# Compressing cached keys and values: a different split into three products, and another share of the page requests

**Profiler page.** One profiled execution on the slowest core, in us unless ns is written; L12 is line 12 of the kernel. 1 busy time (PEld: TensorE's weight loads), 2 busy tenths in 40 slices (PEclk: granted clock), 3 DMA queues, 4 the chain that ended last, 5 costly groups with the idle time before them and its releaser, 6 DMA issues. The chain is left out here.

```text
span 3235.4 us, 59729 instructions
## 1 busy us (share of the span) xinstructions
PE 2771.9 (86%) x20509; PEld 1815.5 (56%) x20509; DVE 1770.2 (55%) x4174; ACT 834.2 (26%) x2116; POOL 838.2 (26%) x1030
## 2 busy tenths in 40 slices
PE   7899997888886899986667868899898869999977
PEld 3344456677775666654445534666565646666633
DVE  3433237888884666553445565544376645555523
ACT  1000000000003666551223311100155524444311
POOL 0000007787780000002056533000111113333200
PEclk9999997888998899986878878999899979999989
DMA  4465585545542332235689764443322139999552
GB/s 171 162 207 179 187 293 160 154 143 151 153 131 65 93 84 72 80 81 163 228 283 303 254 226 153 154 153 111 91 63 83 31 94 379 340 368 349 212 223 78
DMA packets 339173, 558.69 MB, mean 173 GB/s; under 512 B 81230, under 2 KB 221556, under 8 KB 335289
## 3 DMA queue, kind: packets, MB, share of 16 engines
q1 hardware_dynamic: 231928, 323.17, 30.7%
q0 software_dynamic: 58208, 184.82, 17.3%
q10 hardware_dynamic: 48740, 46.89, 4.4%
HBM read 492.93 MB, written 118.25 MB: 189 GB/s over the span
## 5 line engine op out<-in xcount | busy, mean ns | idle before, releaser
L1491 POOL DMA_INDIRECT cmp_pairs<-in_cache_nsa,early_rows x320 | 384.5, 1201 | 325.0 <-POOLq L147 227.7
L1534 PE MATMUL PS<-cmp_xd,early 128*128 128x256 f32 (+1 forms) x1088 | 273.5, 412 | 0.0
L1565 DVE STREAM_TRANSPOSE cmp_xT<-cmp_pairs 128x2048 f32<-128x2048 f32 x65 | 236.8, 3677 | 56.8 <-DMA cmp_pairs<-in_cache_nsa,early_rows 51.5
L1534 PEld LDWEIGHTS PS<-cmp_xd,early 128*128 128x128 f32 x1088 | 225.6, 217 | 32.1 <-issue 0.2
L2239 POOL DMA_DIRECT2D s_fox_kv<-in_cache_fox x256 | 137.7, 538 | 259.4 <-PE PS L2523 201.8
L1237 DVE CUSTOM_DVE_ANT_0 pa_S<-PS,pa_tb 128x128 f32<-128x128 f32 (+3 forms) x352 | 134.4, 420 | 88.4 <-PE PS L1111 40.2
L1333 ACT ACTIVATE pa_S<-pa_S,pa_st 128x63 f32<-128x63 f32 (+8 forms) x288 | 156.0, 545 | 29.3 <-DVE pa_st L1260 29.1
L2239 POOL DMA_DIRECT2D s_sel_kv<-in_cache_nsa x256 | 137.6, 537 | 92.5 <-issue 75.5
L2488 PE MATMUL PS<-ident,s_fox_kv 128*128 128x128 f32 x1024 | 139.6, 281 | 5.9 <-DMA s_fox_kv<-in_cache_fox 3.0
L1534 PE MATMUL PS<-cmp_xT,cmp_w_sum 128*128 128x256 f32 (+1 forms) x544 | 125.9, 388 | 13.6 <-DVE cmp_xT L1565 13.6
L2438 DVE COPY s_fox_kT<-PS 128x512 f32<-128x512 f32 x128 | 88.5, 691 | 88.6 <-PE PS L2488 88.6
(11 more groups left out here) (539 smaller groups left out, 5610.3 us busy)
## 6 DMA issues: line engine op xcount, KB each, us to landing
s_fox_kv<-in_cache_fox POOLq DMA_DIRECT2D x256, 256.0 KB, 6.5
s_fox_kv<-in_cache_fox SPq DMA_DIRECT2D x256, 256.0 KB, 7.1
s_sel_kv<-in_cache_nsa POOLq DMA_DIRECT2D x256, 128.0 KB, 4.9
s_sel_kv<-in_cache_nsa SPq DMA_DIRECT2D x256, 128.0 KB, 4.7
out_dil_sample<-in_cache_dil_w SPq DMA_DIRECT2D x8, 4088.0 KB
cmp_pairs<-in_cache_nsa SPq DMA_DIRECT2D x512, 32.0 KB
HE<-even_o ACTq DMA_DIRECT2D x56, 256.0 KB
HO<-odd_o ACTq DMA_DIRECT2D x56, 184.0 KB
```

What stands on the lines that cost most here:

```text
L1491: nc.gpsimd.indirect_dma_start(pairs[:, x, y], None, halves_of, bass.IndirectOffsetOnAxis(E.early_rows[:, at:at + 1], 0)).then_inc(gathere ...
L1534: last = nc.tensor.matmul(dst, weight, src, start=(l == 0), stop=(l == 7))
L1565: V.transpose(dst, pairs[:, n % SLOTS]).then_inc(turned, 1)
```

**Old kernel.**

- time before, median of three: 3239.73 us (3233.68 to 3248.22)
- profiled execution: 3237.07 us, span 3235.4 us
- busy over the span: PE 2771.9, DVE 1770.2, ACT 834.2, POOL 838.2 us
- granted TensorE clock, mean: 0.913
- 320 gathers of the stage (L1491): 494.2 to 976.7 us (first and last start)
- 512 requests of SyncE (L1455): 501.1 to 946.8 us (first and last start)

**Computes.**

```python
def nsa_compress(rows, pe, w1, w2):
    B, L, G, D = rows.shape
    r = CMP_LEN // CMP_STRIDE
    n_chunk = L // CMP_STRIDE
    n_cmp = n_chunk - r + 1
    ch = rows[:, :n_chunk * CMP_STRIDE].reshape(B, n_chunk, CMP_STRIDE, G, D)
    blk = jnp.concatenate([ch[:, j:j + n_cmp] for j in range(r)], axis=2)
    blk = blk + pe[:, None, :].astype(blk.dtype)
    flat = jnp.swapaxes(blk, 2, 3).reshape(B, n_cmp, G, CMP_LEN * D)
    return jax.nn.silu(flat @ w1) @ w2
```

**Patch.** The three products become Ao, Be and (A+B)(e+o). The block that starts odd is the first plus the second, one chunk on; the block that starts even is the third minus the first two of the same pair. VectorE forms one sum for keys and one for values of each unit, and joins in two operations in place of one. The third product alone waits for the sum. SyncE requests three pages of a round, with its twelve page numbers for a unit loaded in two loads of six (before: one load of eight); ScalarE requests none. The slots go from six to eight. The products have other PSUM banks, and the embedding is put beside the chunks themselves.

```diff
--- before.py
+++ after.py
@@ -1387,8 +1387,8 @@
 
 
 
-    SLOTS = 6
-    BY_POOL, BY_SP, BY_ACT = (0, 1, 2, 3, 4), (5, 6), (7,)
+    SLOTS = 8
+    SHARES = ((range(0, 5), range(5, 8)), (range(0, 5), range(5, 8)))
 
     units = [(None, 0, 1, 32)] + [(b, h, 4, 128) for b in range(DEC_BATCH) for h in range(2)]
     NU = len(units)
@@ -1396,8 +1396,9 @@
     rounds_of = lambda u: units[u][2] if u < NU else 0
     first_group = [sum(x[2] for x in units[:u]) for u in range(NU + 1)]
     source = [(u, q) for u in range(NU) for q in range(units[u][2])]
-    n_gather = [0 if units[u][0] is None else len(BY_POOL) for u, q in source]
-    n_direct = [4 if units[u][0] is None else 4 * len(BY_SP) + 4 * len(BY_ACT) for u, q in source]
+    by_pool, by_sp = (lambda q, k=k: SHARES[q % 2][k] for k in range(2))
+    n_gather = [0 if units[u][0] is None else len(by_pool(q)) for u, q in source]
+    n_direct = [4 if units[u][0] is None else 4 * len(by_sp(q)) for u, q in source]
     landed = lambda v, n: 16 * sum(v[x] for x in range(n + 1) if x % SLOTS == n % SLOTS)
     ODD, EVEN = 0, 1
...
         xT = sb("xT", [128, 2, 8, 8, 128])
-        xd = sb("xd", [128, 2, 2, 4, 4, 128])
+        xs = sb("xs", [128, 2, 4, 4, 128])
...
-        def difference(x, w, l):
-            return xd[:, x % 2, w].rearrange("p (g f) c n -> p g f c n", g=2)[:, :, l % 2, l // 2]
-
-        def pages_by_register(eng, u, mine):
+        def total(x, l):
+            return xs[:, x % 2].rearrange("p (g f) c n -> p g f c n", g=2)[:, :, l % 2, l // 2]
+
+        def pages_by_register(eng, u, share):
 
             b, h = units[u][0], units[u][1]
-            v = E.page_table[b:b + 1, 32 * h:32 * h + 32].rearrange("o (q e) -> o q e", e=8)[:, :, mine[0]:mine[-1] + 1]
-            _, pages = nc.values_load_multi_w_load_instructions(v, engines=(eng.engine,), min_val=0, max_val=N_POOL - 1,
-                                                                skip_runtime_bounds_check_because="the page table names pages of the pool")
+            pages = {}
+            for odd in range(2):
+                mine = share(odd)
+                v = E.page_table[b:b + 1, 32 * h:32 * h + 32].rearrange("o (q e) -> o q e", e=8)[:, odd::2, mine[0]:mine[-1] + 1]
+                _, values = nc.values_load_multi_w_load_instructions(v, engines=(eng.engine,), min_val=0, max_val=N_POOL - 1,
+                                                                     skip_runtime_bounds_check_because="the page table names pages of the pool")
+                for i, q in enumerate((odd, odd + 2)):
+                    for j, y in enumerate(mine):
+                        pages[q, y] = values[len(mine) * i + j]
             return pages
 
-        def load_by_register(eng, n, mine, pages):
+        def load_by_register(eng, n, share, pages):
 
             u, r = source[n]
             x = n % SLOTS
             if n >= SLOTS:
                 eng.wait_ge(turned, n - SLOTS + 1)
-            for i, y in enumerate(mine):
+            for y in share(r):
                 for q in range(4):
-                    eng.dma_start(pairs[32 * q:32 * q + 32, x, y], tokens_of[ds(pages[len(mine) * r + i], 1), q, :, 0:256].rearrange("x t w -> (x t) w")).then_inc(p_in[x], 16)
-
...
+        def late_ps(x):
+
+            at = 1024 * (x % 2)
+            return PS[:, at:at + 256].rearrange("p (g n) -> p g n", g=2)
+
+        def early_ps(x):
+
+            at = 512 + 1024 * (x % 2)
+            return PS[:, at:at + 256].rearrange("p (g n) -> p g n", g=2)
+
+        def total_ps(x):
+
+            at = 2048 + 512 * (x % 2)
             return PS[:, at:at + 256].rearrange("p (g n) -> p g n", g=2)
 
         with nc.Block() as block:
@@ -1472,8 +1485,8 @@
                 for n in range(1, len(source)):
                     u, r = source[n]
                     if r == 0:
-                        pages = pages_by_register(sp, u, BY_SP)
-                    load_by_register(sp, n, BY_SP, pages)
+                        pages = pages_by_register(sp, u, by_sp)
+                    load_by_register(sp, n, by_sp, pages)
                 sp.wait_ge(zero_out, 32)
                 for x in range(2):
                     sp.wait_ge(stored[x], sum(64 for u in range(NU) if u % 2 == x))
@@ -1486,7 +1499,7 @@
                     x = n % SLOTS
                     if n >= SLOTS:
                         pool.wait_ge(turned, n - SLOTS + 1)
-                    for y in BY_POOL:
+                    for y in by_pool(r):
                         at = N_PAGES * b + 32 * h + 8 * r + y
                         nc.gpsimd.indirect_dma_start(pairs[:, x, y], None, halves_of, bass.IndirectOffsetOnAxis(E.early_rows[:, at:at + 1], 0)).then_inc(gathered[x], 16)
                     if n == 1:
@@ -1521,26 +1534,25 @@
                     for c in range(24):
                         f, l = c // 8, c % 8
                         if c == 8:
-                            hold(even_ok, x + 1)
                             hold(x_ok, x - 1)
                         if c == 16:
-                            hold(odd_ok, x + 1)
+                            hold(sum_ok, x + 1)
                         if f == 0:
-                            dst, weight, src = both_ps(x)[:, :, 0:n], w1_sum[:, kv, l], operand(x, O_CHUNK, l)[:, :, 0:n]
+                            dst, weight, src = late_ps(x)[:, :, 0:m], w1[:, kv, 0, l], operand(x, O_CHUNK, l)[:, :, 0:m]
                         elif f == 1:
-                            dst, weight, src = hidden_ps(x)[:, EVEN, :, 0:m], w1[:, kv, 0, l], difference(x, EVEN, l)[:, :, 0:m]
+                            dst, weight, src = early_ps(x)[:, :, 0:m], w1[:, kv, 1, l], operand(x, E_CHUNK, l)[:, :, 0:m]
                         else:
-                            dst, weight, src = hidden_ps(x)[:, ODD, :, 0:m], w1[:, kv, 1, l], difference(x, ODD, l)[:, :, 0:m]
+                            dst, weight, src = total_ps(x)[:, :, 0:n], w1_sum[:, kv, l], total(x, l)[:, :, 0:n]
                         last = nc.tensor.matmul(dst, weight, src, start=(l == 0), stop=(l == 7))
                         if c == 7:
-                            last.then_inc(both_mm, 1)
+                            last.then_inc(late_mm, 1)
                         if c == 23:
                             last.then_inc(hidden, 1)
                         if c == 15 and x:
                             out_layer(x - 1)
 
...
-                def even_differences(x):
+                def totals(x):
                     u, kv = x // 2, x % 2
                     n = units[u][3]
                     hold(hidden, x - 1)
                     hold(turned, first_group[u + 1])
-                    V.tensor_tensor(xd[:, kv, EVEN, :, :, 0:n], xT[:, u % 2, 4 * kv:4 * kv + 4, 0:4, 0:n], xT[:, u % 2, 4 * kv:4 * kv + 4, 4:8, 0:n], ALU.subtract).then_inc(even_ok, 1)
-
-                def odd_differences(x):
-                    u, kv = x // 2, x % 2
-                    h, n = units[u][1], units[u][3]
-                    b = slice(4 * kv, 4 * kv + 4)
-                    if h:
-                        V.tensor_tensor(xd[:, kv, ODD, :, :, 0:1], xT[:, u % 2, b, 0:4, 0:1], xT[:, 1 - u % 2, b, 4:8, 127:128], ALU.subtract)
-                    V.tensor_tensor(xd[:, kv, ODD, :, :, 1:n], xT[:, u % 2, b, 0:4, 1:n], xT[:, u % 2, b, 4:8, 0:n - 1], ALU.subtract).then_inc(odd_ok, 1)
+                    V.tensor_tensor(xs[:, kv, :, :, 0:n], xT[:, u % 2, 4 * kv:4 * kv + 4, 0:4, 0:n], xT[:, u % 2, 4 * kv:4 * kv + 4, 4:8, 0:n], ALU.add).then_inc(sum_ok, 1)
 
                 def join(x):
 
@@ -1585,13 +1589,17 @@
                     n = units[u][3]
                     hold(hidden, x + 1)
...
-                    hold(both_ok, x + 1)
-                    v = both[:, u % 2, kv]
+                        V.tensor_tensor(pb[:, kv:kv + 1], pb[:, kv:kv + 1], late_ps(x)[:, 0, PE_AT:PE_AT + 1], ALU.add)
+                        dve.drain()
+                        V.tensor_scalar(pb2[:, kv:kv + 1], pb[:, kv:kv + 1], 2.0, None, ALU.mult).then_inc(pb_ok, 1)
+                    hold(late_ok, x + 1)
+                    v = late[:, u % 2, kv]
                     shifted = bass.AP(v.tensor, v.offset, [v.ap[0], [1, 2], [129, 2], [1, n]])
-                    V.tensor_tensor(xb[:, kv, :, :, 0:n], hidden_ps(x)[:, :, :, 0:n], shifted, ALU.add).then_inc(x_ok, 1)
+                    V.tensor_tensor(xb[:, kv, :, :, 0:n], early_ps(x)[:, :, 0:n].unsqueeze(1).to_broadcast([128, 2, 2, n]), shifted, ALU.add)
+                    dve.drain()
+                    V.scalar_tensor_tensor(xb[:, kv, EVEN, :, 0:n], total_ps(x)[:, :, 0:n], pb2[:, kv:kv + 1], xb[:, kv, EVEN, :, 0:n], ALU.add, ALU.subtract).then_inc(x_ok, 1)
 
                 def activate(x):
 
...
@@ -1628,8 +1634,7 @@
                     if kv:
                         turn(u + 1, 3)
                     if x + 1 < NX:
-                        even_differences(x + 1)
-                        odd_differences(x + 1)
```

(65 more changed lines are left out.)

**Outcome.** New time over old: 1.0116, so slower.

The kernel became slower: 3277.23 us (median of four, 3275.51 to 3282.87) against 3240.43 us (median of four) before; ratio 1.0116, 95% interval 1.0090 to 1.0142. The profiled execution's span is 3276.5 us against 3235.4 us.

The account below looks back on a forecast made before the run. SyncE's queue was to bound the compression stage at about 31.6 us per half sequence (25.0 us of requests plus two loads) against GpSimd's 30.2; 16 times 1.4 us adds 22 us, the tail unchanged: 3261 us, range 3212 to 3284.

Parts of the forecast that it names:

- The pacemaker changed from GpSimd to SyncE: Compression stage: SyncE's queue would need 31 to 33 us a half sequence, above GpSimd's 30.2 before and 28.2 after.
- GpSimd gains from one sum in place of two subtractions: Compression-stage gathers: waiting for VectorE would cost about 1.5 us where it cost 2.5, so GpSimd could finish some 31 us earlier.
- Requests at 0.52 us each, 25.0 us for 48: SyncE's queue in the compression stage: 48 page requests per half sequence at 0.52 us each, 25.0 us.
- The two loads: SyncE's loading of twelve page numbers per half sequence: 6 to 8 us, estimated from one load of eight at 4.7 us.
- the 22 us that the forecast had for the stage: Compression stage: 16 half sequences, each 1.4 us longer under SyncE's pace, add 22 us.
- Eight slots cannot help a queue that never waits: SyncE's page requests in the compression stage: more slots would bring no gain once its queue never waits; no size given.

**Why the prediction was right in direction and too small in size.**

**The pacemaker changed from GpSimd to SyncE: right, and this is the cause of the loss.** The prediction was that SyncE's queue, with 48 requests and twelve page numbers for each half sequence, would need more than the 30.2 us that GpSimd's gathers set before. It took 515.2 us from first request to last (504.3 to 1019.5 us), against 482.5 us from GpSimd's first gather to its last before, and waited for nobody in that time. With the new request share put on the old products, the queue took 514.3 us and the kernel 3272 us; with the new products and the old requests the kernel took 3199 us. And with the page numbers loaded once in place of 16 times, so that the same twelve pages are requested throughout, at as many requests and bytes, it took 3199 us too. The loss is thus SyncE's issuing, and of that issuing the register loads are the part that puts it over GpSimd's pace: they leave 15 gaps of 7.7 us, and the other 400 us are less than the 447.6 us that the gathers take with the new products.

**GpSimd gains from one sum in place of two subtractions: right.** About 31 us were foreseen. With the new products and the old requests GpSimd's gathers ran from 494.6 to 942.2 us, 447.6 us from first start to last against 482.5 before: 35 us less, and the kernel 39 us faster (3199.26 against 3237.84 us). A gather took 1.20 us in the mean before and 1.08 after. How they collide is read in the timeline: a gather that starts while VectorE adds or subtracts two SBUF tiles ends 0.82 to 0.89 us after VectorE does, in 62 of 63 cases before and 29 of 31 after. The Trainium skill, on the page "SBUF — State Buffer" in the section "SBUF: two separate sides", says that GpSimd cannot write its descriptors while VectorE holds the port that they share, and counts an operation with two SBUF inputs among those that take it against a GpSimd operation reading SBUF; the trace agrees, as 91 of these 94 gathers end only after VectorE's operation.

**Requests at 0.52 us each, 25.0 us for 48: right.** Taking the 15 gaps of 7.7 us off the 515.2 us leaves 400 us, 25.0 us for each of 16 half sequences.

**The two loads: the mis-sized term.** The prediction put them at 6 to 8 us from one load of eight numbers at 4.7 us, and its sum of 31.6 us for a half sequence used 6.6. The fifteen gaps that the loads leave in SyncE's requests measure 6.9 to 8.2 us, 7.7 in the mean, which is 1.1 us more for each, 16 us. The first two loads took 9.4 us (494.84 to 504.26) with nothing requested meanwhile, 2.8 us more than the 6.6. Together that is 19 us, and with the 22 us that the forecast had for the stage nearly the 41.7 us by which the next stage starts later (1058.8 against 1017.1 us). What went wrong is that the 4.7 us were one gap, near the shortest of fifteen (4.6 to 5.6 us, 5.1 in the mean), and that a load was not split into its parts, though the trace of the kernel before has them:

```profile
L1443 SPq TENSOR_LOAD <-in_page_table_ptr x16: 830/990/2686, 494.3 to 916.9; - x16
...
L1443 SPq TENSOR_LOAD <-in_page_table x16: 3430/3809/4426, 497.1 to 918.1; - x16
```

By these medians the pointer of the table takes 0.99 us and eight numbers 3.81 us, 0.48 us each; two pointers and twelve numbers make 7.7 us by this estimate, without the 0.3 us that the mean gap has beside them. After the change a pointer took 0.91 us and six numbers 2.67, and with all twelve numbers in one load these took 5.10 (all medians), so 0.41 us for each number more. The first pointer of the stage took 2.66 us, which is what made the first two loads dearer. The Trainium skill puts such loads at about 200 ns a register (page "Runtime: NRT & Kernel Launch", section "Instruction fetch mechanics"); here a number costs 0.41 us, and the measurement decides.

**Eight slots cannot help a queue that never waits: right.** SyncE's queue was as slow with eight slots and the new products as with six slots and the old ones (515.2 against 514.3 us). What eight slots are worth by themselves was not tried; GpSimd waited 0.9 us for slots with six of them before, so they cannot have been worth much there.

The forecast of 3261 us was 16 us short of the 3277 us measured; the two profiled executions, on which the 41.7 us of the stage were read, lie 41.1 us apart, the medians 36.8.

**What to carry to other kernels.**

An engine that only issues requests has no busy time on the page, so add up what it must issue in one cycle, register loads included, and compare that with the cycle of the engine that sets the pace. Its waits alone do not tell how much room is left, as it can also run ahead. Here SyncE needed 21.4 us of its own for a half sequence (446 us less 103 us of waits, over 16) and GpSimd took 30.2, so 8.8 us of room had to take 16 more requests (8.3 us) and four more numbers in a second load (2.5 us), some 11 us. A change that mends the pacemaker is judged with its own part alone first: the products, with the eight slots, were worth 39 us, and the new request share turned that into a loss of 37.

**What the runs showed of the hardware.**

While SyncE loads page numbers into registers, it issues no request. The loads of the table's pointer took 0.8 us at the least and 0.9 to 1.0 us in the median, those of six numbers 2.67 and of twelve 5.10, so 0.41 us for each number more. Two loads of six left gaps of 6.9 to 8.2 us between the requests, one of twelve 5.8 to 6.8. The first pointer that SyncE loads in the stage took 2.6 to 2.7 us in all six kernels.
